# Gate products moved to a later stretch, norm roots taken on columns, first norm summed by VectorE

**Profile.** One profiled execution on the slowest core, in us unless ns is written; L12 is line 12 of the kernel. 1 busy time (PEld: TensorE's weight loads), 2 busy tenths in 40 slices (PEclk: granted clock), 3 DMA queues, 4 the chain that ended last, 5 costly groups with the idle time before them and its releaser, 6 DMA issues.

```text
span 2546.9 us, 39512 instructions
## 1 busy us (share of the span) xinstructions
PE 2419.7 (95%) x14953; PEld 2015.4 (79%) x14953; DVE 1540.9 (61%) x3333; ACT 1082.6 (43%) x1972; POOL 0.2 (0%) x4
## 2 busy tenths in 40 slices
PE   7998889999898899999999899899998899999998
PEld 3853678888684799997797899897897688878885
DVE  3567553333477765657675666656756655558893
ACT  3236333223226554543402545542303454557882
POOL 0000000000000000000000000000000000000000
PEclk8999999999999999999999999999999899999999
DMA  8348422333224566553323466443322565459997
GB/s 325 96 148 285 144 83 93 98 97 94 82 83 152 174 192 183 167 170 100 95 76 113 153 199 195 148 131 97 103 75 75 205 186 178 133 200 349 330 356 278
DMA packets 182492, 410.08 MB, mean 161 GB/s; under 512 B 20256, under 2 KB 20512, under 8 KB 181792
## 3 DMA queue, kind: packets, MB, share of 16 engines
q1 hardware_dynamic: 182304, 407.56, 49.0%
HBM read 406.43 MB, written 1.05 MB: 160 GB/s over the span
## 4 chain that ended last, share of the span: by engine, by line
PE 88%; DVE 8%; ACT 1%; issue 1%; DMA 1%; SPq 0%; DVEq 0%; ACTq 0%
PE bank L817 11%; PE bank L821 11%; PE bank L820 11%; PE bank L1042 8%; PE bank L1059 5%; PE bank L1062 5%; PE bank L1063 5%; PE bank L779 5%; PE bank L837 3%; PE bank L840 3%; PE bank L841 3%; PE bank L906 2%; PE bank L969 2%; PE bank L1017 2%; PE bank L1194 1%
## 5 line engine op out<-in xcount | busy, mean ns | idle before, releaser
L2222 DVE TENSOR_TENSOR WL<-ring,WH 128x512 fp32r<-128x512 f32 x632 | 412.2, 688 | 251.9 <-ACT WH L1605 250.6
L1605 ACT ACTIVATE WH<-ring 128x512 fp32r<-128x512 f32 x632 | 375.4, 625 | 299.4 <-PE bank L817 204.1
L2307 DVE TENSOR_TENSOR WLE<-slots,WHE 128x1024 fp32r<-128x1024 f32 x231 | 281.4, 1224 | 122.9 <-ACT WHE L1605 119.5
L1605 ACT ACTIVATE WHE<-slots 128x1024 fp32r<-128x1024 f32 x231 | 244.7, 1061 | 114.4 <-PE bank L1059 112.9
L817 PE MATMUL bank<-AH,WH 128*128 128x256 f32 (+1 forms) x864 | 274.1, 317 | 1.0 <-DVE WL L2222 1.0
L821 PE MATMUL bank<-AH,WL 128*128 128x256 f32 (+1 forms) x864 | 273.4, 316 | 0.0
L820 PE MATMUL bank<-AL,WH 128*128 128x256 f32 (+1 forms) x864 | 272.2, 315 | 0.0
L1042 PE MATMUL bank<-X,ring 128*128 128x256 f32 x1024 | 248.1, 389 | 5.4 <-ACT A L1605 5.4
L1042 PEld LDWEIGHTS bank<-X,ring 128*128 128x128 f32 x1024 | 189.8, 192 | 40.8 <-issue 7.6
L821 PEld LDWEIGHTS bank<-AH,WL 128*128 128x128 f32 x864 | 163.4, 189 | 12.7
L817 PEld LDWEIGHTS bank<-AH,WH 128*128 128x128 f32 x864 | 162.3, 188 | 11.9 <-issue 1.2
(11 more groups left out here) (345 smaller groups left out, 4782.9 us busy)
## 6 DMA issues: line engine op xcount, KB each, us to landing
ring<-stream SPq DMA_DIRECT2D x992, 256.0 KB, 2.8
slots<-experts SPq DMA_DIRECT2D x264, 512.0 KB, 5.1
con<-consts SPq DMA_DIRECT2D x1, 3204.0 KB, 12.9
X<-xin SPq DMA_DIRECT2D x1, 2048.0 KB, 10.1
par<-params SPq DMA_DIRECT2D x1, 1302.5 KB, 5.8
LAST<-final_rows SPq DMA_DIRECT2D x1, 1024.0 KB, 4.8
out<-ZO SPq DMA_DIRECT2D x4, 256.0 KB, 2.0
con<-consts SPq DMA_DIRECT2D x1, 132.0 KB, 2.7
```

The source lines that it names most:

```text
L1605: return nc.scalar.activation(o, i, fn, **kw)
L2222: V.tensor_tensor(WL[:, s % SPLIT, :], ring[:, c % RING, :], WH[:, s % SPLIT, :].bitcast(F32), ALU.subtract).then_inc(w_taken, 1)
L2307: V.tensor_tensor(WLE[:, s % PAIR_SPLIT, :], pair(pair_of(s)), WHE[:, s % PAIR_SPLIT, :].bitcast(F32), ALU.subtract).then_inc(pair_taken, 1)
```

**Timings so far.**

| | us |
|---|---|
| median of 3 runs | 2540.64 (2532.92 to 2546.59) |
| profiled execution | 2548.69 |
| its span in the trace | 2546.9 |
| TensorE matmul busy | 2419.7 (95%) |
| VectorE busy | 1540.9 (61%) |
| ScalarE busy | 1082.6 (43%) |
| chain that ended last, TensorE's share | 88% |

**Computes.**

```python
def rmsnorm(x, g):
    xf = x.astype(jnp.float32)
    y = xf * lax.rsqrt(jnp.mean(xf * xf, axis=-1, keepdims=True) + EPS)
    return (y * g.astype(jnp.float32)).astype(x.dtype)

def modulate(x, g, shift, scale):
    return rmsnorm(x, g) * (1 + scale) + shift

def rwkv7_branch(...):
    ...
    _, y = lax.scan(step, s0, seq)
    ym = jnp.mean(y, axis=-1, keepdims=True)
    yv = jnp.mean(jnp.square(y - ym), axis=-1, keepdims=True)
    y = ((y - ym) * lax.rsqrt(yv + RWKV_GN_EPS)).reshape(B, S, RWKV_W) * gn_g + gn_b
    ...
```

**Patch.** Filling: eleven of a layer's gate products stand later. The stretch ahead of the levels holds 13 in place of 16, the scan's opening 4 in place of 6, the three steps between chunks one each in place of three, and the last stretch, after the second mean of the recurrence's norm, 21 in place of 10.

Norms 1 to 4: the sums of squares are multiplied with one column of the 1/1024 matrix, 128 tokens at a time, so that the mean of a token stands on its partition, one column per 128 tokens. Root and reciprocal act on those two or four columns. VectorE multiplies the identity by each column and by 1024, and TensorE multiplies the 1/1024 matrix by that, which puts the reciprocal root of every token on every partition again; the scaling reads it from the bank.

Norm 0: VectorE sums the squares in place of TensorE. The low parts of the first four weight chunks are written one by one between the norm's blocks.

End: the first half of the experts' last sums stands at pair `r == 30` of the last round (its 33 pairs are numbered from 0), and its statistics at `r == 31`.

```diff
-SCAN_OPEN, SCAN_FIRST, SCAN_NEXT, SCAN_MID = (6, 4), 0, 3, 2
-TAIL_GATES = (5, 6, 10)
+LEVELS_OPEN = 2 * KD - 3
+SCAN_OPEN, SCAN_FIRST, SCAN_NEXT, SCAN_MID = (4, 4), 0, 1, 2
+TAIL_GATES = (5, 6, 21)
...
@@ TensorE, norm_end
                 else:
-                    ins = pe.matmul(NORM[:, 0:tt], cn("mean_d"), RS[:, 0:tt], start=True, stop=True)
+                    for t in range(tt // P):
+                        ins = pe.matmul(NORM[:, t:t + 1], RS[:, t * P:(t + 1) * P], cn("mean_d", 0, 1), start=True, stop=True)
                 ins.then_inc(n_mm, 1)
+                if ni < 5:
+
+                    for t in range(tt // P):
+                        pe.wait_ge(n_spread, spread_before(ni) + t + 1)
+                        ins = pe.matmul(NORM[:, t * P:(t + 1) * P], cn("mean_d"), RS[:, t * P:(t + 1) * P], start=True, stop=True)
+                        if t == tt // P - 1:
+                            ins.then_inc(n_back, 1)
...
@@ TensorE, experts
+                    if r == 30 and k == len(ROUNDS) - 1:
+                        back_to_tokens(k, (0,))
...
-                back_to_tokens(len(ROUNDS) - 1)
+                back_to_tokens(len(ROUNDS) - 1, (1,))
...
@@ TensorE, start
-                if g in (1, 2):
-                    for j in range(4 * g - 4, 4 * g):
-                        ins = mean_square(0, TT, j)
-                    if g == 2:
-                        ins.then_inc(n_mm, 1)
+                if g == 2:
+
+                    pe.wait_ge(n_first, KD - 1)
+                    pe.matmul(FIRST_NORM[:, 0:TT], cn("mean_d"), RS[:, 0:TT], start=True, stop=True).then_inc(n_mm, 1)
...
@@ TensorE, ahead of the levels
-                gates(2 * KD)
+                gates(LEVELS_OPEN)
...
@@ ScalarE, norm_root
+                if 0 < ni < 5:
+                    f(token_root[:, 0:tt // P], NORM[:, 0:tt // P], ACT.Sqrt, bias=eps).then_inc(n_root, 1)
+                    return
...
@@ VectorE, norm
-                link(V.reciprocal(RS[:, 0:tt], RS[:, 0:tt]))
+                if 0 < ni < 5:
+
+                    link(V.reciprocal(token_root[:, 0:tt // P], token_root[:, 0:tt // P]))
+                    for t in range(tt // P):
+                        V.tensor_scalar(RS[:, t * P:(t + 1) * P], ident, token_root[:, t:t + 1], float(D),
+                                        ALU.mult, ALU.mult).then_inc(n_spread, 1)
+                    root = NORM
+                else:
+                    link(V.reciprocal(RS[:, 0:tt], RS[:, 0:tt]))
+                    root = RS
...
+                    if between is not None:
+                        between(j)
+                    upto = j + 1 if between is not None and j < AHEAD else j
+                    for n in range(lows, upto if low is not None else 0):
...
@@ VectorE, experts
+                    if r == 31 and k == len(ROUNDS) - 1:
+                        for t in range(2):
+                            token_stats(0, t)
...
@@ VectorE, start
+            for j in range(1, KD):
+                dve.wait_ge(n_sq, j + 1)
+                if j > 1:
+                    dve.wait_ge(n_first, j - 1)
+                V.tensor_tensor(RS[:, 0:TT], SQ[:, 0, 0:TT] if j == 1 else RS[:, 0:TT], SQ[:, j, 0:TT],
+                                ALU.add).then_inc(n_first, 1)
...
-                low_to(PROJ_START[0] + AHEAD)
-
-            norm(0, TT, lambda j, s: modg[:, 0, j, s:s + 1], lambda j, s: mod[:, 0, j, s:s + 1], PH, PL, first_gains)
+            norm(0, TT, lambda j, s: modg[:, 0, j, s:s + 1], lambda j, s: mod[:, 0, j, s:s + 1], PH, PL, first_gains,
+                 lambda j: low_to(PROJ_START[0] + min(j + 1, AHEAD)))
```

More of the change, by code:

```diff
@@ L193, in mixer_fill @@
     branch(2)
-    gate(2 * KD)
+    gate(LEVELS_OPEN)
     for slot in range(10):
@@ L455, in build @@
         cs = small(177, 8 * KD + 6)
+        token_root = small(252, 4)
         Q0, K0, U0, VG, VV = (view(2048 * n, 4, TT) for n in range(5))
@@ L580, in build @@
         n_mean, n_c, n_sum = sem("norm_mean"), sem("norm_centred"), sem("norm_sum")
+        n_first = sem("norm_first_sum")
         n_out = sem("norm_written")
+        n_spread, n_back = sem("norm_spread"), sem("norm_back")
         dve_chain, act_chain = sem("dve_chain"), sem("act_chain")
@@ L1162, in hidden_turned, with back_to_tokens @@
                     ins.then_inc(e_turned, 1)
-            def back_to_tokens(k):
-                for half in range(2):
+            def back_to_tokens(k, halves=(0, 1)):
+                for half in halves:
                     for i, _, kind in sides(k):
@@ L2032, in copy_units, with norm @@
                     free(V.tensor_copy(d, take()[0:d.shape[0], 0:d.shape[1]]))
-            def norm(ni, tt, gain, shift, high, low, gains_of=None):
+            def norm(ni, tt, gain, shift, high, low, gains_of=None, between=None):
                 if ni >= 5:
@@ L2045, in norm @@
                 dst = X if shift is None else SQ
+                lows = 0
                 for j in range(KD + 1):
@@ L2049, in norm @@
                             cols = slice(s * T, (s + 1) * T)
-                            ins = V.scalar_tensor_tensor(dst[:, j, cols], X[:, j, cols], gain(j, s), RS[:, cols],
+                            if j == 0 and 0 < ni < 5:
+                                dve.wait_ge(n_back, ni)
+                            ins = V.scalar_tensor_tensor(dst[:, j, cols], X[:, j, cols], gain(j, s), root[:, cols],
                                                          ALU.mult, ALU.mult)
                         ins.then_inc(n_x, 1)
-                    if j and low is not None:
-                        dve.wait_ge(n_a, KD * ni + j)
+                    if between is not None:
+                        between(j)
+                    upto = j + 1 if between is not None and j < AHEAD else j
+                    for n in range(lows, upto if low is not None else 0):
+                        dve.wait_ge(n_a, KD * ni + n + 1)
                         for s in range(tt // T):
@@ L2058, in norm @@
                             if shift is None:
-                                ins = V.tensor_tensor(low[:, j - 1, cols], X[:, j - 1, cols], high[:, j - 1, cols].bitcast(F32),
+                                ins = V.tensor_tensor(low[:, n, cols], X[:, n, cols], high[:, n, cols].bitcast(F32),
                                                       ALU.subtract)
                             else:
-                                ins = V.scalar_tensor_tensor(low[:, j - 1, cols], SQ[:, j - 1, cols], shift(j - 1, s),
-                                                             high[:, j - 1, cols].bitcast(F32), ALU.add, ALU.subtract)
+                                ins = V.scalar_tensor_tensor(low[:, n, cols], SQ[:, n, cols], shift(n, s),
+                                                             high[:, n, cols].bitcast(F32), ALU.add, ALU.subtract)
                         ins.then_inc(a_lo, 1)
+                    lows = upto
             def summed(ni, tt, j, u):
@@ L2426, in expert_round, with token_stats @@
                             spread_kept(i)
+                    if r == 31 and k == len(ROUNDS) - 1:
+                        for t in range(2):
+                            token_stats(0, t)
                 weighted_low(k, 1)
+            def token_stats(half, t):
+                dve.wait_ge(e_sum, 2 * half + t + 1)
+                return V.bn_stats(STATS[:, 2 * t + half, :], bank[4 + 2 * half + t][:, :])
             def experts():
@@ L2433, in experts @@
                     expert_round(k)
[L2434 to L2440, removed]
+                for t in range(2):
+                    link(token_stats(1, t))
+                    V.bn_aggr(MOMENTS[:, t, :], STATS[:, 2 * t:2 * t + 2, :].rearrange("p a b -> p (a b)")).then_inc(z_var, 1)
                 dve.wait_ge(last_in, 16)
@@ L2873, in _unit_bases, with spread_before @@
     return out
+def spread_before(ni):
+    return sum(TT // P if n < 3 else T // P for n in range(1, ni))
 def tile_unit(j):
```

**Outcome.** New time over old: 0.9959, so close to no change.

| | before | after |
|---|---|---|
| median, 19 runs each | 2546.15 us | 2536.42 us (2527.32 to 2548.87) |
| ratio | | 0.9959, 95% interval 0.9947 to 0.9972 |
| profiled execution | 2548.69 us | 2531.51 us |
| its span | 2546.9 us | 2529.7 us |

The change saves 0.41%, 10.4 us of 2546 (7.1 to 13.5), where 19 us was forecast. The forecast of 2521.5 us started from 2540.64, the median of three runs; the median of 19 runs of the same kernel is 5.5 us above that, so 5.5 of the 14.9 us between 2521.5 and 2536.42 are the starting point's and not the change's. The two profiled spans lie 17.2 us apart, more than the medians: the pair has to be read by stages, with what belongs to one execution alone set aside.

The account below looks back on a forecast made before the run. The prediction took TensorE, busy for 95% of the span, to bound the kernel. Its terms, 6 + 8.6 + 4 + 0.5 = 19 us saved from 2540.64 us, gave 2521.5 us, with a range of 2509 to 2534.

Parts of the forecast that it names:

- Tails: End of the recurrence in both layers: eleven gate products moved there remove TensorE's wait, 3.1 us each, 6 us in all.
- Norms 1 to 4: Between sums and first product: root and reciprocal on columns save 3 us (512 columns) or 1.3 (256) per norm, 8.6 us.
- First norm: Start: four low weight parts leave the first product's path, 2.4 us; mean squares leave TensorE, 1.6 us; 4 us in all.
- End: Kernel's end: two statistics go ahead of the last wait while TensorE's products there only move, 0.5 us saved.

**Why the prediction was wrong.**

The change made the kernel faster, as forecast, but by 10.4 us (7.1 to 13.5) and not by 19. The time came mainly from the eleven gate products moved into each recurrence's last stretch: by the traces 6.8 to 7.9 us of it. What failed is the term "3 us for each of the two norms with 512 columns, 1.3 us for each with 256: 8.6 us", where 3.8 us were found, and two smaller ones, the first norm and the end.

- **Tails: forecast 6 us, the traces show 6.8 to 7.9.** TensorE waited 2.59 us in each layer for a gate bank, and that wait is gone in both; three products went from ahead of the levels for 1.29 us, and no gap of the recurrence opened as a wait. In the first layer 0.96 us for VectorE's last chain went too, and the wait ahead of the out-projection grew from 1.04 to 1.70 us, the one loss: 3.4 us in all. In the second layer the old wait had also let the granted clock fall, so that the eight gate products behind it took 5.33 us in place of 3.72, and this tail gave 4.5 us; the forecast had no term for that. Where the clock stays up in both tails, as in some of the other traces, the two give 6.8. With the products moved alone the kernel took 2541.84 us, ratio 0.9989 (0.9972 to 1.0006): the interval includes such a gain but doesn't show it by itself.
- **Norms 1 to 4: forecast 8.6 us, found 3.8 (2.5, 1.3, 0.0 and -0.1).** Root and reciprocal on columns shrank as said (0.69 to 0.26 us, 3.35 to 0.18). The spread and the product behind it took 1.89 us in norm 1 and 2.45 in norm 2, not 1.5. Nor do the prediction's own figures add up to 3 us: root and reciprocal give 3.55, the spread takes 1.5, which leaves 2.05, and no reason is given for the rest. If it was to come from the 2.05 us mean, that mean was slow because TensorE's granted clock was at its lower level there; in norm 2 it was 1.12 us before and is 1.05 after. Last, the forecast put nothing on the clock behind the wait. The first products of norms 3 and 4 start 0.8 us sooner but meet 4.7 to 5.7 us of half clock in place of 3.5 to 3.8, so that 96 products later nothing is left. With products added that only keep TensorE busy in these waits, norm 3's stretch met none, and from the same start the same work was done 1.9 us sooner. The columns alone gave a ratio of 1.0002 (0.9976 to 1.0027).
- **First norm: forecast 4 us, found 1.7 at 61 us of the span, and no gain to be told by 315 us.** The first product starts 4.9 us sooner. But the low parts of four weights were moved between the norm's blocks, not off VectorE, and the fifth weight's low part still comes behind all eight blocks: VectorE reaches it at 52.96 us, 53.58 before. TensorE waits 1.4 to 2.8 us there in every kernel with the new start. The sum looked at what stands ahead of the first product alone. The part by itself gave 1.0000 (0.9976 to 1.0024).
- **End: forecast 0.5 us gained, found about 0.8 lost.** "TensorE's products there only move" was wrong: they had filled the gap in which ScalarE and VectorE weight the last product. Moved ahead they cost 1.12 us in line, and a wait of 1.15 us opens; the statistics done early give back 0.28. With the end alone put back the kernel took 2539.90 us, which its interval doesn't part from the changed kernel's time.

Together: 6.8 to 7.9 for the tails, 3.8 for norms 1 to 4 and 0 to 1.7 for the first norm, less 0.8 for the end, is 9.8 to 12.6 us, against 10.4 (7.1 to 13.5) measured. The parts were read from traces, each within some tenths; none of the single parts is resolved by its own timing. Left out of this sum is a loss that may or may not be the change's: in the three later norms whose code is the same, the products that sum the squares met the lower clock in six of twelve cases in the four kernels with columns and in two of twelve in the four without, about 3 us more per kernel. If that is the change's, the sum is 6.8 to 9.6 us. That the sum lies near the measured gain is therefore no proof of each part.

The two profiled executions differ by 17.2 us because others than the change speak in them. Between 887 and 1054 us, where the program is the same, the changed one gained 6.4 us: TensorE issued its products at another pace at the same granted clock. Before:

```profile
900.00:920.00 20.00, 20.00 (x172) 20.00 (x172) 12.26 (x26) 9.77 (x21) 0.00 (x0) 1.00 0.62 200
```

After:

```profile
890.00:910.00 20.00, 20.00 (x179) 20.00 (x178) 12.54 (x26) 10.20 (x22) 0.00 (x0) 1.00 0.59 190
```

The half clock explains norm 3, by what the rows show: TensorE waits, and the granted clock falls to its lower level within the wait. The lower stretch did not end sooner for the products that came sooner: it ended 8.80 us behind the last sum before and 9.58 after, so the products that started sooner did more of their work at half speed. The Trainium skill, "TensorE: Matmul & The Clock Gate", section "HAM oscillation — how this bites in real kernels", describes the same in other kernels, a wait after which the next group of products starts at the lower clock; this case's traces agree, with 2.9 to 6.0 us of it behind each norm of the changed kernel and its parts, and none behind three norms once the waits were filled.

**What to carry to other kernels.**

Price a shortened wait at the first product behind it and again some twenty microseconds later: here two of four norms gave all of their gain back to TensorE's lower clock, and the start lost 2 us of its 4.9 at once to work that had only been moved on the same engine. Filling work that stands in program order has two values, its own time and the gap that it hides; moving it pays where it lands in an open wait (the tails) and costs where it uncovers one (the end). Where a stretch that the change doesn't touch moves by 6 us between two profiles, read the parts locally and take the total from many runs.

**What the runs showed of the hardware.**

- TensorE has two paces of 128x256 products in the streams of split weights, at a granted clock of 1.00 in both: 113 or 118 ns from start to start (179 or 172 records in 20 us). One holds for most or all of a stage of 150 to 280 us, and the same stage can have the other in the trace of another kernel. Of the eight traces three show the slower in the stage at 887 to 1054 us (6.4 us), and the gate products alone, the norms alone and the first norm alone show it at 1430 to 1690 us, for some 8 us. It was not tied to the change, and its cause is open. By the Trainium skill, "TensorE: Matmul & The Clock Gate", section "Wait — 56ns, not 53.3ns?", 256 columns back to back would take 109 ns (an estimate from its rule); both measured paces are longer, and the measurement decides.
- The lower clock can come after the work has resumed. With twelve products added in a wait of norm 1 and 3.99 us of it left open, the first product ran at full clock (0.47 us), and 0.9 us later one of the same kind took 0.63 us.
- A product with one column is not cheap: eight passes of 128x128 by one column took 1.05 us, 0.97 of it busy with weight loads, hardly less than two passes of 512 columns at full clock (1.12 us).
- VectorE's reciprocal on 512 columns took 3.35 us, 4.9 times an addition of two tensors of that size (0.69 us); on four columns it took 0.18 us.
